# Last mixer's projections: three of the eight squares for the norms moved on ScalarE to a place between the activations of the ninth and tenth tile

## The diff under test

ScalarE squares the k tiles 5, 6 and 7 right after the SiLU of tile n = 8, behind waits for the SiLUs of the tiles up to 7 and for tile 15, and the other five where all eight stood. The order of the eight norms on all engines becomes 5, 6, 7, 4, 0, 1, 2, 3.

```diff
@@ -2277,7 +2277,7 @@
-    NORMS = (4, 5, 6, 7, 0, 1, 2, 3)
+    NORMS = (5, 6, 7, 4, 0, 1, 2, 3)
@@ -2480,7 +2480,12 @@
             for n in range(5, 8):
                 silu(n)
             split_hi(k, act, first + 23)
-            for n in range(8, 11):
+            silu(8)
+            act.wait_ge(silu_done, 8)
+            act.wait_ge(k.tile_full.sem, k.tile_full.at(16))
+            for n in NORMS[0:3]:
+                act.activation(rs[:, n, :], k.qkv[:, n, :], ACT.Square).then_inc(sq_done, 1)
+            for n in range(9, 11):
                 silu(n)
             read_out(24, 1)
             silu(11)
@@ -2490,7 +2495,7 @@
             act.wait_ge(silu_done, 12)
-            for n in NORMS:
+            for n in NORMS[3:8]:
                 act.activation(rs[:, n, :], k.qkv[:, n, :], ACT.Square).then_inc(sq_done, 1)
             split_hi(k, act, first + 27)
```

## The program it belongs to

```python
def l2norm(x):
    xf = x.astype(jnp.float32)
    return xf * lax.rsqrt(jnp.sum(xf * xf, axis=-1, keepdims=True) + NORM_EPS)
...
        h = rmsnorm_2(x, w_norm_mix[l])
        proj = h @ w_mix_in[l]
        (sc_b, sc_c, sc_h, gq, gk, gv, gz, ga, gb, sq, sk, sv) = split_columns(proj)

        y_sc = sc_b * causal_dwconv(sc_c * sc_h, w_sconv[l])

        qkv = jax.nn.silu(causal_dwconv(jnp.concatenate([gq, gk, gv], axis=-1), w_gdn_conv[l]))
        gq, gk, gv = jnp.split(qkv, 3, axis=-1)
...
        o = gated_delta_rule_chunked(l2norm(heads(gq)), l2norm(heads(gk)), heads(gv), g, beta)
        o = rmsnorm_2(o, w_gdn_norm[l]) * jax.nn.silu(heads(gz).astype(f32))
```

## The kernel as it stood

| | |
|---|---|
| median of 3 executions | 2040.53 us (2040.0 to 2042.28) |
| profiled execution, its own time | 2042.77 us |
| its span in the trace | 2041.0 us |
| mean granted TensorE clock | 0.98 |
| TensorE matmul busy | 1957.6 us (96%) |
| VectorE busy | 1120.6 us (55%) |
| ScalarE busy | 736.6 us (36%) |
| GpSimd busy | 180.0 us (9%) |
| HBM traffic over the span | 82 GB/s |

### Its profile

The page is one execution under the profiler, slowest core; times in us unless marked ns, Lnnn a source line. Parts: engine busy times, 40 slices in busy tenths (PEclk is TensorE's granted clock), DMA queues, the critical chain, the costliest instruction groups (busy, mean ns, idle before and its releaser), DMA issues. The chain is left out here.

```text
span 2041.0 us, 27257 instructions
## 1 busy us (share of the span) xinstructions
PE 1957.6 (96%) x10481; PEld 1592.9 (78%) x10481; DVE 1120.6 (55%) x1628; ACT 736.6 (36%) x1150; POOL 180.0 (9%) x178
## 2 busy tenths in 40 slices
PE   7999999999999988889999999999988999999998
PEld 7788688888788865568888788788777688888786
DVE  6435456556535546536565643657554567777532
ACT  7433442222324445434222232425533342222323
POOL 2201020000002004401000000200131020000001
PEclk9999999999999998899999999999998999999999
DMA  6411232332233610023323223323000223322321
GB/s 232 126 42 43 62 93 84 108 97 90 98 101 78 167 40 1 1 83 96 100 85 110 94 93 94 91 74 93 31 13 2 72 83 90 115 83 95 101 83 41
DMA packets 135495, 167.73 MB, mean 82 GB/s; under 512 B 28354, under 2 KB 102631, under 8 KB 135399
## 3 DMA queue, kind: packets, MB, share of 16 engines
q1 hardware_dynamic: 135219, 166.37, 26.5%
q10 hardware_dynamic: 180, 0.05, 0.0%
HBM read 164.29 MB, written 2.10 MB: 82 GB/s over the span
## 5 line engine op out<-in xcount | busy, mean ns | idle before, releaser
L195 PE MATMUL bank<-h_hi,w_hi 128*128 128x512 f32 x2192 | 861.5, 393 | 23.1 <-DVE h_lo L423 6.8
L196 PE MATMUL bank<-h_lo,w_hi 128*128 128x512 f32 x2192 | 856.4, 391 | 0.0
L197 PE MATMUL bank<-h_hi,w_lo 128*128 128x512 f32 x2192 | 856.1, 391 | 0.0
L142 DVE TENSOR_TENSOR w_lo<-raw,w_hi 128x1024 fp32r<-128x1024 f32 x274 | 334.6, 1237 | 581.8 <-ACT w_hi L136 581.3
L195 PEld LDWEIGHTS bank<-h_hi,w_hi 128*128 128x128 f32 x2192 | 413.4, 189 | 118.9 <-issue 13.0
L136 ACT CAST w_hi<-raw 128x1024 fp32r<-128x1024 f32 x274 | 284.8, 1048 | 598.6 <-PE bank L195 588.0
L197 PEld LDWEIGHTS bank<-h_hi,w_lo 128*128 128x128 f32 x2192 | 413.3, 189 | 86.3
L196 PEld LDWEIGHTS bank<-h_lo,w_hi 128*128 128x128 f32 x2192 | 413.4, 189 | 85.9 <-issue 1.4
L1501 ACT ACTIVATE scratch<-scratch 128x512 f32<-128x512 f32 x66 | 41.8, 633 | 250.2 <-DVE scratch L1565 250.2
L323 POOL TENSOR_TENSOR tail<-keep 128x512 f32<-128x512 f32 x7 | 10.0, 1422 | 1239.3 <-ACT keep L307 1223.4
L1564 DVE SCALAR_TENSOR_TENSOR scratch<-keep,vecs,scratch 128x512 f32<-128x512 f32 x88 | 66.2, 752 | 10.2 <-DVE scratch L1563 1.2
(11 more groups left out here) (464 smaller groups left out, 1873.4 us busy)
## 6 DMA issues: line engine op xcount, KB each, us to landing
raw<-in_w_up SPq DMA_DIRECT2D x176, 256.0 KB, 3.0
raw<-in_w_down SPq DMA_DIRECT2D x44, 512.0 KB, 3.2
raw<-in_w_ffn_up SPq DMA_DIRECT2D x88, 256.0 KB, 3.2
raw<-in_w_mix_in SPq DMA_DIRECT2D x24, 512.0 KB, 3.7
raw<-in_w_ffn_down SPq DMA_DIRECT2D x22, 512.0 KB, 3.4
raw<-in_w_mem_kv SPq DMA_DIRECT2D x16, 512.0 KB, 4.9
raw<-in_a_w_in SPq DMA_DIRECT2D x16, 512.0 KB, 3.6
raw<-in_a_w_out SPq DMA_DIRECT2D x8, 512.0 KB, 4.5
```

The source lines that it names most:

```text
L142: dve.tensor_tensor(k.w_lo[n % RING][:, :], k.raw[n % RING][:, :], k.w_hi[n % RING][:, :].bitcast(F32), ALU.subtract)\
L195: a = pe.matmul(out, sh, mh, start=first, stop=False)
L196: pe.matmul(out, sh, ml, start=False, stop=False)
L197: c = pe.matmul(out, sl, mh, start=False, stop=last)
```

## On the chip

New time over old: 0.9966, so close to no change.

| | before | after |
|---|---|---|
| median, same chip | 2041.14 us (2040.0 to 2042.28) | 2034.18 us (seven of eight executions within 2031.1 and 2035.7) |
| profiled execution, its own time | 2042.77 us | 2032.84 us |
| its span | 2041.0 us | 2031.1 us |
| mean granted TensorE clock | 0.98 | 0.987 |
| TensorE matmul busy | 1957.6 us | 1951.2 us |

The ratio is 0.9966, with a 95% interval of 0.9957 to 0.9976: 7.0 us less, where 2.2 us (2038.3 us from 2040.53) were forecast with a range down to 2036.7. The eighth execution of the changed kernel took 2219.15 us at a granted clock of 0.936, a slower state of the chip, and is left out of the ratio; without it the median is 2034.01 us.

The account below looks back on a forecast made before the run. TensorE was taken to set the pace, stalled 2.49 us for a bank freed by VectorE's z read. Moving three squares saves 1.6 us, or some 2.4 us if the clock stays up: 2038.3 us, range 2036.7 to 2040.3.

Parts of the forecast that it names:

- The chain: Changed stage: eight ScalarE squares delay casts, weight residuals and VectorE's z read; moving three brings these 1.6 us earlier.
- The clock in the stage: TensorE's second four norm sums, 5.40 us at clock 0.50: with the shorter stall it stays up, giving another 1.8 us.
- The forecast that ScalarE's logarithm would then eat part of it: Products after the norm sums need the first norm tile's logarithm, so they start near 1441.5 instead of 1443.96 us.
- The forecast of 2.4 us for this case: Changed stage: total gain some 2.4 us if the clock doesn't fall, 1.6 us if it still does.
- what follows is dense TensorE work and moves with it: Behind the products after the norm sums: TensorE work is dense, so the gain of 1.6 or 2.4 us carries through.
- The strongest way to a slower kernel: Present clock drop stays and two more short gaps later each cost 1.8 us: 2040.5 - 1.6 + 3.6 = 2042.5 us.
- the stage's own sum: Changed stage: 1.6 us from the earlier z read if the clock still falls, some 2.4 us if it doesn't.

## Review

### Why the prediction was wrong

The kernel took 7.0 us less, for two reasons. About 2.2 us were gained in the stage of the change. The larger part, some 4.8 us (7.0 less 2.2), is TensorE's clock behind it, where no code was touched. In the delta stage (`stage_delta`, which follows) the profiles show 112.70 us in place of 116.56 for the same 1,513 instructions, with a mean granted clock of 0.94 in place of 0.91. What lies behind the delta stage was another 1.1 us shorter, with a granted clock of 0.76 in place of 0.52 over the seven microseconds in which a wait of 3.38 us ends. With the idle time of the delta stage filled by matmuls without use, the kernel before and the changed kernel were 1.3 us apart (2033.6 and 2032.26 us) instead of 7.0, and the kernel before took 108.84 us for its delta stage.

- The chain was read rightly. The stall of 2.49 us hung on VectorE's z read, that on the weight residuals, those on ScalarE's casts, and those on the eight squares. The prediction moved the z read 1.6 us forward and shrank the stall to 0.9 us; counted from the activation of n = 8, the read came 1.54 us earlier (25.20 us against 26.74) and the stall was 0.95 us. With three more squares put at the old place the stall was 2.49 us and the time 2039.94 us, that of the kernel before.
- The squares were free where they went. The prediction held the wait of 2.85 us for large enough and expected no table load; 1.29 us of it were left and no load appeared.
- The clock in the stage stayed up, as the prediction thought likely: its second four sums took 3.70 us in place of 5.40. That the shorter stall kept it up, as the prediction had it, is not shown: with three more squares at the old place the sums took 3.70 us too, behind a stall of 2.49 us. The forecast that ScalarE's logarithm would then eat part of it held too, with a wait of 0.74 us. The forecast of 2.4 us for this case stands against 2.23 measured.
- The step that failed is the last of the sum, "what follows is dense TensorE work and moves with it". It was true of the stage's last four tiles and false of the delta stage behind them, where TensorE waits 4.8, 2.4 and 2.1 us. The waits did move along unchanged (4.80 and 4.81, 2.44 and 2.44 us), but what they cost did not: behind the one of 2.44 us the same matmuls took 3.23 us before and 1.73 us after. The prediction named none of these waits, though among the 40 slices of the profile's page the only one below nine tenths of full clock after 900 us lies in it (1530 to 1581 us). Its rows could not have told which waits would lose their fall, but they would have widened the range by several microseconds both ways.
- The strongest way to a slower kernel, two more falls of the clock, was the right mechanism with the opposite sign. The prediction priced one fall at 1.8 us, and took it for a risk alone.
- The range ended at 2036.7 us, 2.5 us above the median that came. Its lower end allowed for nothing but the stage's own sum, and a gain of over 0.2% was given a chance of 0.08, where 0.34% came. That the time fell as forecast owes only its smaller part, 2.2 us, to the working; the other 4.8 us went the same way by luck.

What decides between the short and the long delta stage was narrowed and not settled. It is neither the moved squares themselves (they stayed at the new place in the kernel that ran 2039.94 us), nor the half-speed sums ahead (absent in an execution of that kernel whose delta stage took 116.27 us), nor the stall of 2.49 us (0.92 us in an execution with five added matmuls whose delta stage took 116.59 us), nor the time since the kernel's start (1471.81 and 1471.82 us gave 113.64 and 116.27). With five matmuls of 0.45 us handed to TensorE just ahead of the delta stage, seven of ten executions ran 2036.2 to 2038.6 us and three 2040.3 to 2041.2. That fits a clock which the chip changes at instants of its own, against which the kernel's waits fall differently when the work between them is lengthened or shortened; this was argued from the runs and not tested by itself. The Trainium skill, "TensorE: Matmul & The Clock Gate", Part 1, calls the activity window of the clock gate free-running, not reset when a kernel starts. By that rule equal waits may or may not be followed by a fall, and this case's traces agree, with 3.23 and 1.73 us behind equal waits of 2.44 us.

### What to carry to other kernels

Where TensorE sets the pace, look for waits behind the changed place like those of 2.1 to 4.8 us here, and at the granted clock behind each, in every later stage: a shift of 2 us can change which of them are followed by half speed, and the two falls that can be read off directly cost 1.7 us (5.40 less 3.70) and 1.5 us (3.23 less 1.73). A gain several times what the path gives should be tested by filling those waits with idle matmuls in both kernels; if the distance shrinks, much of it was the clock. The filling itself can be as good a change: it gave the kernel before 7.9 us where the moved squares gave 7.0, and the ratios, 0.9965 and 0.9966, do not tell the two apart. Together they gave little more (2032.26 us).

### What the runs showed of the hardware

- A wait of 2.44 to 2.49 us is followed by the lower level (0.50, which is 1.2 GHz) in some executions and not in others: the same stall of 2.49 us ahead of the norm sums was followed by 5.40 us for the four sums (eight records) in the kernel before and by 3.70 us in the kernel with three more squares.
- Eight matmuls that nobody reads, of 0.9 us each at full clock, placed in waits of 4.8, 2.4 and 2.1 us, shortened a stage from 116.56 to 108.84 us in the kernel before, with a granted clock of 1.00 in place of 0.91. In the changed kernel the clock still fell behind waits of 0.80 us and less (0.57 over eight microseconds), so a long wait is not needed for a fall.
- A stage of one and the same code and data took 112.55, 112.70, 113.64, 116.27, 116.56 and 116.59 us in six profiled executions, with the granted clock at 0.95, 0.94, 0.94, 0.91, 0.91 and 0.91.
